# Start of a two-layer recurrent and attention step on eight cores: the first input chunk in quarters, and four weight blocks scaled by another engine

## What was changed

The first chunk is loaded, rounded, squared and split in four quarters of two tiles each, where it was done in two halves. Its first weight block is loaded ahead of it. GpSimd adds the two squares of a quarter, and TensorE sums four tiles of pairs where it summed eight tiles of squares. Weight blocks 0, 1, 3 and 4 are no longer multiplied by the gain in place: ScalarE makes the high half from the raw block in eight copies with a scale, and VectorE makes the low half in eight operations, raw * gain - high. GpSimd keeps the low halves of blocks 2 and 5. In chunk 0, projections 1 to 7 run all passes with the high weights first, then the passes with the low weights. On VectorE the taps come ahead of the weights' work of a step.

```diff
-LOW_U_BY_DVE = (6, 7)
-U_ITEMS = {0: (3, 4), 1: (5,), 2: (6,), 3: (7,)}
+U_GAINED_BY_ACT = (0, 1, 3, 4)
+U_GAINED = (2, 5, 6, 7)
+LOW_U_BY_DVE = (1, 3, 4, 6, 7)
+U_ITEMS = {0: (3,), 1: (4, 5), 2: (6,), 3: (7,)}
...
-            s.dma_start(m.x_raw[0][:, half(0), :], A["x0"][:, half(0), :]).then_inc(x_ld[0][0], 16)
             load_item(s, 0)
-            s.dma_start(m.x_raw[0][:, half(1), :], A["x0"][:, half(1), :]).then_inc(x_ld[0][1], 16)
+            for q in range(4):
+                s.dma_start(m.x_raw[0][:, 2 * q:2 * q + 2, :], A["x0"][:, 2 * q:2 * q + 2, :]).then_inc(x0_ld[q], 16)
...
-                if c == 0 and i in LOW_U_BY_DVE:
-                    pe.wait_ge(wu_lo_dve, LOW_U_BY_DVE.index(i) + 1)
-                elif c == 0:
-                    pe.wait_ge(wu_lo, i)
+                if c == 0:
+                    pe.wait_ge(wu_hi, i + 1)
+                    for k in range(KT):
+                        for x in (m.x_hi, m.x_lo):
+                            mm(U[n % 3][:, 0:w], m.w_hi[i][:, k, :], x[0][:, k, 0:w], start=(k == 0 and x is m.x_hi), stop=False)
+                    if i in LOW_U_BY_DVE:
+                        pe.wait_ge(wu_lo_dve, LOW_U_BY_DVE.index(i) + 1)
+                    else:
+                        pe.wait_ge(wu_lo, [2, 5].index(i) + 1)
+                    for k in range(KT):
+                        last = mm(U[n % 3][:, 0:w], m.w_lo[i][:, k, :], m.x_hi[0][:, k, 0:w], start=False, stop=(k == KT - 1))
+                    last.then_inc(u_done, 1)
+                    return
...
-                sums(0)
-                pe.wait_ge(x_hi, 1)
                 pe.wait_ge(wu_hi, 1)
-                passes(m.w_hi, m.x_hi, range(4))
-                sums(1)
...
+                for q in range(4):
+                    pe.wait_ge(x0_hi, q + 1)
+                    passes(m.w_hi, m.x_hi, q)
+                    if q == 0:
+                        pe.wait_ge(wu_lo0, 1)
+                    passes(m.w_lo, m.x_hi, q)
+                    pe.wait_ge(x0_lo, q + 1)
+                    last = passes(m.w_hi, m.x_lo, q)
+                    if q == 3:
+                        last.then_inc(u_done, 1)
+                    if q:
+                        sums(q - 1)
+                sums(3)
...
+            def first_quarter(q):
+                e = slice(2 * q, 2 * q + 2)
+                act.wait_ge(x0_ld[q], 16)
+                f(m.x_hi[0][:, e, :], m.x_raw[0][:, e, :], ACT.Copy).then_inc(x0_hi, 1)
+                f(m.sq[:, e, :], m.x_raw[0][:, e, :], ACT.Square).then_inc(sq0_done, 1)
+
             def input_weights(i):
-                act.wait_ge(wu_g, i + 1)
-                f(m.w_hi[i][:, :, :], m.w_raw[i][:, :, :], ACT.Copy).then_inc(wu_hi, 1)
+                if i in U_GAINED_BY_ACT:
+                    w_loaded(act, i)
+                    for k in range(KT):
+                        last = f(m.w_hi[i][:, k, :], m.w_raw[i][:, k, :], ACT.Copy, scale=prm(k, R_G))
+                    last.then_inc(wu_hi, 1)
...
-            x_high(0, 0)
-            squares(0, 0)
             input_weights(0)
-            squares(0, 1)
-            x_high(0, 1)
+            for q in range(4):
+                first_quarter(q)
+            input_weights(1)
             act.wait_ge(ids, 5)
             root_table()
             rms(1, m.rs[0][:, :])
-            input_weights(1)
             input_weights(2)
...
+            def input_low(i, done):
+                v.wait_ge(wu_hi, i + 1)
+                if i in U_GAINED_BY_ACT:
+                    for k in range(KT):
+                        last = stt(m.w_lo[i][:, k, :], m.w_raw[i][:, k, :], prm(k, R_G), m.w_hi[i][:, k, :].bitcast(F32), ALU.mult, ALU.subtract)
...
+            def first_low(q):
+                e = slice(2 * q, 2 * q + 2)
+                v.wait_ge(x0_hi, q + 1)
+                v.wait_ge(sq0_done, q + 1)
+                low(m.x_lo[0][:, e, :], m.x_raw[0][:, e, :], m.x_hi[0][:, e, :], x0_lo)
...
+            input_low(0, wu_lo0)
+            for q in range(4):
+                first_low(q)
+            gain(2)
+            input_low(1, wu_lo_dve)
             recurrence_parameters()
-            gain(0)
...
-            gain(1)
...
             inverse(1, m.rs[0][:, :])
-            gain(2)
             for n in range(END):
...
-                for j in U_ITEMS.get(n, ()):
-                    gain(j)
-                for j in U_ITEMS.get(n - 1, ()):
-                    if j in LOW_U_BY_DVE:
-                        v.wait_ge(wu_hi, j + 1)
-                        low(m.w_lo[j][:, :, :], m.w_raw[j][:, :, :], m.w_hi[j][:, :, :], wu_lo_dve)
                 if 1 <= n <= STEPS:
                     for k in range(1, CONV_W):
                         conv_tap(n - 1, k)
+                for j in U_ITEMS.get(n, ()):
+                    if j in U_GAINED:
+                        gain(j)
+                for j in U_ITEMS.get(n - 1, ()):
+                    if j in LOW_U_BY_DVE:
+                        input_low(j, wu_lo_dve)
...
+            def first_pair(q):
+                g.wait_ge(sq0_done, q + 1)
+                x = m.sq[:, 2 * q, :]
+                tt(x, x, m.sq[:, 2 * q + 1, :], ALU.add).then_inc(sq0_pair, 1)
...
-            g.wait_ge(sq_done, 1)
-            x_low(0, 0)
-            g.wait_ge(sq_done, 2)
-            x_low(0, 2)
-            input_weights(1)
+            for q in range(4):
+                first_pair(q)
             input_weights(2)
```

More of the change, by code:

```diff
@@ L283, in build @@
         x_ld = [[sem(f"x{i}_ld{h}") for h in range(2)] for i in range(2)]
+        x0_ld = [sem(f"x0_ld_quarter{q}") for q in range(4)]
         w_ld = [sem(f"w{s}_ld") for s in range(SLOTS)]
@@ L291, in build @@
         sq_done, mem_tree, tree, tree_top, ss_done, rt_done, r_ready = (sem(n) for n in "sq_done mem_tree tree tree_top ss_done rt_done r_ready".split())
+        sq0_done, sq0_pair, x0_hi, x0_lo = (sem(n) for n in "sq0_done sq0_pair x0_hi x0_lo".split())
         wu_g, wu_hi, wu_lo0, wu_lo, wu_lo_dve, x_hi, x_lo0, x_lo = (sem(n) for n in "wu_g wu_hi wu_lo0 wu_lo wu_lo_dve x_hi x_lo0 x_lo".split())
@@ L333, in w_loaded, with x_loaded @@
             eng.wait_ge(w_ld[item % SLOTS], 16 * (item // SLOTS + 1))
+        def x_loaded(eng, c, h):
+            eng.wait_ge(x_ld[c % 2][h], 16 * ((c + 1) // 2))
         def low_ready(eng, j):
@@ L471, in project @@
                     pe.wait_ge(uc_ready, n - 2)
-                if c == 0 and i in LOW_U_BY_DVE:
-                    pe.wait_ge(wu_lo_dve, LOW_U_BY_DVE.index(i) + 1)
-                elif c == 0:
-                    pe.wait_ge(wu_lo, i)
+                if c == 0:
[11 more added lines that the diff above has]
+                    return
                 for k in range(KT):
                     if i == 0 and k == KT - 2:
-                        pe.wait_ge(x_lo0, c + 2)
+                        pe.wait_ge(x_lo0, c)
                     elif i == 0 and k % 2 == 0:
-                        pe.wait_ge(x_lo, 3 * c + k // 2)
+                        pe.wait_ge(x_lo, 3 * (c - 1) + k // 2 + 1)
                     x, xl = m.x_hi[c % 2][:, k, 0:w], m.x_lo[c % 2][:, k, 0:w]
@@ L487, in first_projection, with sums, passes @@
             def first_projection():
[L490 to L494, removed]
+                def sums(q):
+                    pe.wait_ge(sq0_pair, q + 1)
+                    last = mm(SS[:, 0:XC], m.ones[:, :], m.sq[:, 2 * q, :], start=(q == 0), stop=(q == 3))
+                    if q == 3:
                         last.then_inc(ss_done, 1)
-                def passes(w, x, ks):
-                    for k in ks:
+                def passes(w, x, q):
+                    for k in (2 * q, 2 * q + 1):
                         last = mm(U[0][:, 0:XC], w[0][:, k, :], x[0][:, k, :], start=(w is m.w_hi and x is m.x_hi and k == 0),
@@ L797, in squares @@
                 n = xwidth(c)
-                if c:
-                    act.wait_ge(ss_done, ss_of_chunk(c - 1))
-                act.wait_ge(x_ld[c % 2][h], 16 * (c // 2 + 1))
+                act.wait_ge(ss_done, ss_of_chunk(c - 1))
+                x_loaded(act, c, h)
                 f(m.sq[:, half(h), 0:n], m.x_raw[c % 2][:, half(h), 0:n], ACT.Square).then_inc(sq_done, 1)
@@ L804, in x_high @@
                 n = xwidth(c)
-                act.wait_ge(x_ld[c % 2][h], 16 * (c // 2 + 1))
+                x_loaded(act, c, h)
                 f(m.x_hi[c % 2][:, half(h), 0:n], m.x_raw[c % 2][:, half(h), 0:n], ACT.Copy).then_inc(x_hi, 1)
-            def input_weights(i):
-                act.wait_ge(wu_g, i + 1)
-                f(m.w_hi[i][:, :, :], m.w_raw[i][:, :, :], ACT.Copy).then_inc(wu_hi, 1)
+            def first_quarter(q):
[3 more added lines that the diff above has]
+                f(m.sq[:, e, :], m.x_raw[0][:, e, :], ACT.Square).then_inc(sq0_done, 1)
+            def input_weights(i):
+                if i in U_GAINED_BY_ACT:
[3 more added lines that the diff above has]
+                    last.then_inc(wu_hi, 1)
```

(29 more changed lines are left out.)

## The computation

```python
def rmsnorm(x, g):
    y = x * lax.rsqrt(jnp.mean(x * x, axis=-1, keepdims=True) + EPS)
    return y * g
...
hn = rmsnorm(x, norm_g[0])
u, g_main, q_mem, g_mem = jnp.split(hn @ w_in[0], [1024, 2048, 2560], axis=-1)
uc, cbuf = causal_conv(u, conv0[0], conv_w[0], conv_b[0])     # 4 taps
r = jax.nn.sigmoid(block_diag(uc, wa) + ba)
i = jax.nn.sigmoid(block_diag(uc, wx) + bx)
a = jnp.exp(-8 * r * softplus(-lam))
h = scan(a, jnp.sqrt(1 - a * a) * (i * uc))
```

## The kernel as it stood

| | before |
|---|---|
| time, median of 3 runs | 624.89 us (624.12 to 626.41) |
| profiled execution's own time | 619.75 us |
| its span on the slowest core (core 3) | 618.0 us |
| spans of the 8 cores | 609.4 to 618.0 us |
| TensorE busy | 590.5 us (96%) |
| VectorE, ScalarE, GpSimd busy | 429.8, 413.5, 474.8 us |
| TensorE busy from 30 to 35 us, and from 45 to 50 us | 3.39 and 3.84 of 5.00 us |
| TensorE busy from 60 to 180 us | 120.00 of 120.00 us |
| granted TensorE clock, 0 to 260 us | 1.00 |
| the same, 400 to 500 us | 0.93 |

### Profiler output for the unedited kernel

The page is one execution under the profiler, slowest core; times in us unless marked ns, Lnnn a source line. Parts: engine busy times, 40 slices in busy tenths (PEclk is TensorE's granted clock), DMA queues, the critical chain, the costliest instruction groups (busy, mean ns, idle before and its releaser), DMA issues.

```text
span 618.0 us, 9885 instructions; the slowest of 8 cores (609.4 to 618.0 us)
## 1 busy us (share of the span) xinstructions
PE 590.5 (96%) x3684; PEld 525.6 (85%) x3684; DVE 429.8 (70%) x658; ACT 413.5 (67%) x694; POOL 474.8 (77%) x408
## 2 busy tenths in 40 slices
PE   7989999999999999879999999999899999998994
PEld 6868888888888887778998999999799998888993
DVE  6998769889979999897786585203832568988113
ACT  5577998998998899962847645235746336776541
POOL 1799479689689599999945799978899924465492
PEclk9999999999999999989899989899889889999997
DMA  8900300300300332236525533537466433232301
GB/s 231 313 0 2 112 2 0 112 2 0 105 1 2 136 103 75 96 103 216 193 67 174 173 129 106 165 119 215 162 200 193 142 132 103 70 103 70 107 31 69
DMA packets 19296, 66.95 MB, mean 108 GB/s; under 512 B 2480, under 2 KB 4400, under 8 KB 18864
## 3 DMA queue, kind: packets, MB, share of 16 engines
q1 hardware_dynamic: 19248, 66.32, 32.9%
HBM read 62.86 MB, written 3.46 MB: 107 GB/s over the span
## 4 chain that ended last, share of the span: by engine, by line
PE 64%; DVE 14%; ACT 8%; POOL 7%; issue 4%; DMA 2%; DVEq 0%; SPq 0%; ACTq 0%; POOLq 0%
PE bank L484 21%; PE bank L573 18%; PE bank L729 14%; PE bank L536 4%; ACT P L923 2%; PE bank L597 2%; DVE w_raw L1084 2%; POOL m L1594 1%; POOL w_lo L1515 1%; POOL carry L1598 1%; POOL a L1576 1%; DMA w_raw<-in_w 1%; DMA x_raw<-in_x 1%; PE bank L662 1%; DVE P L1284 1%
## 5 line engine op out<-in xcount | busy, mean ns | idle before, releaser
L1515 POOL TENSOR_TENSOR w_lo<-w_raw,w_hi 128x512 fp32r<-128x512 f32 x154 | 215.9, 1434 | 48.5 <-ACT w_hi L826 48.5
L484 PE MATMUL bank<-x_hi,w_hi 128*128 128x420 f32 (+1 forms) x312 | 114.4, 367 | 0.4 <-POOL w_lo L1501 0.3
L484 PE MATMUL bank<-x_hi,w_lo 128*128 128x420 f32 (+1 forms) x312 | 109.4, 351 | 0.0
L484 PE MATMUL bank<-x_lo,w_hi 128*128 128x420 f32 (+1 forms) x312 | 109.3, 350 | 0.0
L826 ACT ACTIVATE w_hi<-w_raw 128x1024 fp32r<-128x1024 f32 x82 | 84.5, 1049 | 23.8 <-DVE w_raw L1091 11.8
L1175 DVE SCALAR_TENSOR_TENSOR uc<-bank,prm,uc 128x416 f32<-128x416 f32 (+1 forms) x120 | 77.0, 642 | 5.2 <-ACT uc L856 2.4
L484 PEld LDWEIGHTS bank<-x_hi,w_hi 128*128 128x128 f32 x312 | 58.5, 188 | 23.6 <-issue 21.8
L1576 POOL TENSOR_TENSOR a<-aa 128x416 f32<-128x416 f32 (+1 forms) x40 | 41.2, 1030 | 31.1 <-ACT bank L849 31.0
L729 PE MATMUL bank<-z_hi,w_hi 128*128 128x388 f32 (+1 forms) x192 | 61.0, 318 | 0.6 <-POOL z_lo L1501 0.3
L842 ACT ACTIVATE thr<-bank,dvp 64x416 f32<-64x416 f32 (+1 forms) x80 | 48.0, 600 | 19.4 <-PE bank L536 18.5
L729 PE MATMUL bank<-z_lo,w_hi 128*128 128x388 f32 (+1 forms) x192 | 60.5, 315 | 0.0
(11 more groups left out here) (218 smaller groups left out, 1526.9 us busy)
## 6 DMA issues: line engine op xcount, KB each, us to landing
w_raw<-in_w SPq DMA_DIRECT2D x90, 512.0 KB, 3.7
x_raw<-in_x SPq DMA_DIRECT2D x8, 840.0 KB, 8.5
mn_raw<-in_mem_T SPq DMA_DIRECT2D x2, 1024.0 KB, 5.9
x_raw<-in_x SPq DMA_DIRECT2D x2, 784.0 KB, 7.5
x_res<-in_x_res SPq DMA_DIRECT2D x1, 1552.0 KB, 7.0
out_y<-y SPq DMA_DIRECT2D x4, 260.0 KB, 2.6
ks<-in_cache_k SPq DMA_DIRECT2D x2, 512.0 KB, 5.1
vs<-in_cache_v SPq DMA_DIRECT2D x2, 512.0 KB, 6.6
```

Of the source, the lines that this page charges most:

```text
L484: last = mm(U[n % 3][:, 0:w], a[i][:, k, :], b, start=(k == 0 and q == 0), stop=(k == KT - 1 and q == 2))
L1515: last = tt(m.w_lo[s][:, half(h), :], m.w_raw[s][:, half(h), :], m.w_hi[s][:, half(h), :].bitcast(F32), ALU.subtract)
```

## A guess before measuring

TensorE, short of operands in the first 46 us and then busy without a gap to 180 us, was taken as the bound, so gate products 2 starting 3.7 us sooner gave 624.9 - 3.7 = 621.2 us, range 618.6 to 624.8 us.

## On the chip

Run time went up by 1.9%.

The changed kernel took 639.35 us (median) where the kernel before took 625.92 us beside it. The ratio is 1.019, with a 95% interval of 1.0159 to 1.0221: slower by about 11.9 us (0.019 x 625.92). Runs in which part of the chip ran at a clearly lower clock are left out of every ratio here, three of the five in the last experiment among them.

What follows compares the result with a forecast made beforehand.

Steps and rivals of the forecast that it cites:

- the price of the low halves: VectorE takes three more low halves, estimated at 1.8 us each.
- up to 2.8 us for one: At the start, one of VectorE's low quarters was said to take up to this long beside GpSimd.
- the busiest engine: ScalarE was expected to be busiest, with gate products 2 starting near 42.5 us, 3.7 us sooner.
- its way to a slower kernel: ScalarE's 5.6 us of copies go first, low quarters take 2.8 us each: 627 us; slower by over 0.5%: 0.07.
- The clock: TensorE's granted clock, given as 1.00 from gate products 2 at 46.22 us to 180 us, busy without a gap.
- The sum at gate products 2: Projections 1 and 2 end near 30 us, gate products 2 start near 42.5 us, 3.7 us sooner; nearly all reaches the end.
- the first convolution: Step 0's convolution on VectorE, said to end near 28 us; before, it let gate products 0 start at 33.69 us.
- The root: At the start, after VectorE's low quarters, said to come 1 to 2 us later than before.
- the reciprocal: Follows the root at the start, takes 2.76 us, and was said to be later with it by 1 to 2 us.
- the quarters: ScalarE's four quarters of copy and square after the first high half, about 1.8 us each, until some 16.5 us.
- VectorE's low quarters: They follow ScalarE's quarters at the start, at up to 2.8 us for one beside GpSimd.

Runs made afterwards that it cites:

- the last experiment: Blocks 3 and 4 treated as before, quarters and blocks 0 and 1 still changed, against the changed kernel; 616.20 and 619.25 us, ratio 1.004 to 1.009 to the kernel before.
- the worst run: Weight block 4 alone treated as before, against the changed kernel; 624.04 us, ratio 1.0169 to the kernel before.

## Looking back

### Why the prediction was wrong

It forecast 621.2 us, 3.7 us faster than before, from gate products 2 starting near 42.5 us instead of 46.22. They started at 54.8 us on the slowest core, and the time rose by 1.9%.

**The main cause: VectorE's small operations were locked to GpSimd's.** The step that failed is the price of the low halves. The prediction put three more of them on VectorE at 1.8 us each. Two of the three, for weight blocks 1 and 3, measured 2.18 us, eight operations of 0.27 us. The one for block 4 measured 10.44 us, because GpSimd was making squares at that time, and each of the eight ended with the GpSimd operation beside it (1.67 us beside 1.63, 0.97 beside 0.93). That is 8.6 us over the price, and it stood in VectorE's queue ahead of everything that gate products 2 need. With GpSimd's squares held back and nothing else altered, the eight took 2.18 us again, gate products 5 came at 66.8 to 69.1 us in place of 72.9 to 75.9 us, and the loss fell from 1.9% to 1.0%. The prediction had used this effect, "up to 2.8 us for one" operation of 840 columns beside GpSimd, but only as a factor on one wide operation, and not for operations cut in eight. The count of operations was the size to look at: one of 1,024 columns took 2.12 us beside GpSimd and 1.22 us alone, while eight of 128 columns took 10.44 and 2.18. That comparison is read from the traces; no run put one wide low half in the place of the eight at the same moment.

The prediction also took ScalarE for the busiest engine, and its way to a slower kernel went through ScalarE's added copies. From 40 to 46 us on the slowest core ScalarE was busy for 2.73 us and VectorE for all 6.00.

The Trainium skill, page "SBUF — State Buffer", section "Who interferes with whom", says that the port pair which VectorE and GpSimd share is an exclusive lock, that a VectorE instruction with two SBUF inputs contends with a GpSimd instruction that reads SBUF, and that issue order decides who blocks. The trace agrees: each of block 4's eight operations ended with a GpSimd operation, and an operation of 8 columns took 2.28 us beside a GpSimd operation of 2.40. The traces also show the other side: the convolution's three taps, with one input in PSUM, took 2.00 us with squares beside them and 2.01 to 2.02 us elsewhere.

**The clock, which the prediction left at 1.00.** It did not ask what a longer idle time of TensorE would do. After 6.6 us without work the granted clock was 0.50 until almost 60 us on the slowest core, and the step from gate products 2 to 3 took 7.0 to 8.3 us on the eight cores where it had taken 5.65: 1.3 to 2.6 us. Before the change, waits of 1.61 and 1.16 us were followed by no fall. This part rides on the first term. Another does not: the wait before gate products 0 was now 2.03 us in place of 1.61, and behind it the granted clock from 30 to 40 us was 0.83 on four of the eight cores. There gate products 1 followed after 7.2 us in place of 5.65, so that core 2, which was 1.7 us ahead at gate products 0, was only 0.1 us ahead at gate products 1. The clock is not the main cause, though. With TensorE kept busy by products of constants through the longest wait, the granted clock from 46 to 60 us was 0.88 or 1.00 in place of 0.50 to 0.69, and the ratio was still 1.018, since VectorE set the pace.

**The sum at gate products 2 was too hopeful by itself.** The prediction had the first convolution end near 28 us, over 5 us before the 33.69 us at which gate products 0 had started, and let 3.7 us of that arrive at gate products 2. But in the kernel before, VectorE needs 6.6 us from the end of projection 3 (39.46 us) to the value that gate products 2 wait for (46.08 us, from 45.50 + 0.58): scaling, a gain, a low half, three taps and two gate operations. Timeline of VectorE before the change, core 3:

```profile
39.46 0.60 DVE L1158 TENSOR_TENSOR bank<-bank,rstd 128x420 f32<-128x420 f32 x1 [0.27 <-PE bank L484]
39.97 1.36 DVE L1084 TENSOR_TENSOR w_raw<-w_raw,prm 128x1024 f32<-128x1024 f32 x1
41.25 1.90 DVE L1094 TENSOR_TENSOR w_lo<-w_raw,w_hi 128x1024 fp32r<-128x1024 f32 x1
...
45.50 0.58 DVE L1188 SCALAR_TENSOR_TENSOR q<-a,bank 128x416 f32<-128x416 f32 x1
```

The change leaves the same operations in that chain. Projection 3 ended 0.1 to 2.2 us sooner, so nothing near 3.7 us could come. With the low halves of blocks 3 and 4 left out altogether the kernel was at 1.003 of the time before, and gate products 2 started at 44.8 to 49.0 us on the eight cores, where they had started at 45.0 to 46.6. The latest, 48.97 us, was on the slowest core, where the wait before gate products 0 was 3.0 us with a lower clock behind it, and where the gain and the low half of the chain took 2.36 and 2.60 us beside GpSimd.

**The start.** The root was said to come 1 to 2 us later: it came 1.7 us later (19.92 against 18.18 us, each on the slowest core). But the reciprocal behind it was said to follow at once and started 5.5 us later (24.73 against 19.20 us), for VectorE still had the end of block 1's low half and the recurrence parameters to do, one of their operations held 2.28 us by GpSimd. The first convolution ended near 30.9 us and not 28. The root's own delay fits by its size, but not in every term: ScalarE was done with the quarters at 14.5 us and not 16.5, and VectorE's low quarters took 1.6 us each (6.53 us over 4), not up to 2.8. Gate products 0 were still 1.5 to 2.6 us sooner than before on the eight cores: this part was right in its direction, and far below the over 5 us that the convolution's end near 28 us would have given.

**The sums.** Gate products 5 were 10.2 to 11.8 us late on the eight cores, and the measured loss is about 11.9 us; the start accounts for it. What stays open is the spread between the cores. Spans rose by 10.9 to 20.1 us; a part of that is that the profiled execution of the kernel before, at 619.75 us, was 6.2 us under its median of 625.92. The rise was largest on core 2, where the granted clock from 300 to 540 us was 0.87 after and 0.94 before; on core 3 it was 0.88 and 0.94, on the others 0.94 or 0.95 after and 0.96 or 0.97 before. On another chip this stretch ran at 0.99 to 1.00 in a kernel with the same delay at the start (the one with products of constants), so it isn't the delay alone. The cause stays open.

### What to carry to other kernels

Before work is moved to VectorE in many small operations with both inputs in SBUF, look at what GpSimd does in that stretch: the price is not eight times a short operation but up to eight times a GpSimd operation. One wide operation paid once here (2.12 us in place of 1.22); an operation with an input in PSUM did not pay at all. And when the gain of a shorter queue is summed, start from the next chain that has to follow the last producer (here 6.6 us of VectorE behind projection 3), as that is where an early start is lost again. Look too at whether a wait of TensorE grows when its operands come sooner: here 1.61 us became 2.03, and on half of the cores the clock fell behind it.

### What the runs showed of the hardware that was not expected

Beside GpSimd an eight-part operation on VectorE stretched from 2.18 to 12.36 us in the worst run, almost six times, while GpSimd was hardly slowed: a square of 840 columns took 1.63 us beside it and 1.57 us (3.14 over 2) with VectorE mostly on other work. Beside one wide VectorE operation GpSimd did pay: a square that it began while VectorE's gain of 1,024 columns ran took 2.57 us.

A wait of TensorE of about 2 us had different sequels on cores that run the same program. After a wait of 2.0 us before gate products 0, the clock from 30 to 40 us was 0.83 on cores 0, 2, 3 and 7 and 1.00 on cores 4, 5 and 6.
